# First loads of an eight-core decoder trunk: X's first tile in one piece, weights and X through GpSimd's queue in order of use

## What was changed

X's tile 0 becomes one load on SyncE instead of two. GpSimd waits for the small vector of constants (cvec) only, then issues weight loads 0 and 1, X tile 1, weight loads 2 and 3, and X tiles 2, 3 and 4, none of which waits for a landing. X tile 5 is loaded by SyncE when weight load 8 has landed. The constants (pooling, masks, gating weights, bias) are loaded behind weight load 12, and the mixer's first weights behind load 16, both formerly behind load 7. Two of the four squares of the first tile go to VectorE. In the scheduler the value matmuls get a slack of 1.5 us instead of 0.5, run 0 may take any of the eight PSUM banks for gate and up, and the estimated landings are others, so that the order on each engine may differ throughout the program.

```diff
--- before.py
+++ after.py
@@ -33,9 +33,10 @@
 HEAD_PERM = [0, 4, 1, 5, 2, 6, 3, 7]
 MASKV = -1.0e30
 
-X_LANDS = {(0, 0): 9.7, (0, 1): 12.5, (1, 0): 21.2, (1, 1): 23.7, (2, 0): 32.4, (2, 1): 35.0, (3, 1): 90.0, (4, 1): 96.0, (5, 1): 102.0}
-W_LANDS = {0: 15.5, 1: 18.5, 2: 26.7, 3: 29.7}
-HEAD_GATE = {0: (0, 0), 1: (0, 0), 2: (1, 0), 3: (1, 0)}
+X_LANDS = {0: 7.5, 1: 18.5, 2: 30.0, 3: 35.5, 4: 41.0, 5: 95.0}
+MASKLAG = 2.5
+PVLAG = 1.5
+W_LANDS = [11.0, 14.0, 21.5, 24.5]
 NFRONT = 6
 FILLS = 2
 SKEW = 2
@@ -214,6 +215,7 @@
 
     def take(self, owner, anywhere=False):
         h = Hold(self, owner)
+        h.careful = anywhere and owner.run.fast
         if anywhere:
             h.among = tuple(range(len(self.held)))
         return h
@@ -226,7 +228,7 @@
         more = self.lead.more
         if more is not None and more.given < hold.behind:
             return []
-        if more is not None and more.asked > more.given and len(hold.among) == 8:
+        if more is not None and more.asked > more.given and hold.careful:
             whole = [i for i in range(len(self.held)) if self.full[i] and
                      (self.held[i] is None or self.held[i].left == 0 or self.held[i].owner.kind not in ("qp", "qs"))]
             if len(whole) == 1:
@@ -242,6 +244,7 @@
         self.added = False
         self.among = ring.only
         self.behind = 0
+        self.careful = False
         self.ops = []
         self.left = 0
         self.place = -1
@@ -319,7 +322,7 @@
         self.half_old = None
         self.pt_old = None
         self.land = {k: Op(-1, "", "x", k, 0.0, [], [], [], fin=v) for k, v in X_LANDS.items()}
-        self.xw = {(b, k): self.land[tile_at(XTILES, b), k // 4 if b < 9 else 1] for b in range(NB) for k in range(8)}
+        self.xw = {(b, k): self.land[tile_at(XTILES, b)] for b in range(NB) for k in range(8)}
         self.runs = [Run(n=i, tiles=fast_tiles(r["b0"], r["b1"]) if i in FAST else split_tiles(r["b0"], r["b1"], 4),
                          fast=i in FAST, **r) for i, r in enumerate(RUNS)]
         self.mixers = [Mix(n=i, tiles=split_tiles(m["zb0"], m["zb1"]), otiles=split_tiles(m["ob0"], m["zb1"]), **m)
@@ -371,6 +374,9 @@
             sq.append(s)
 
         def square(s):
+            if nm.style == "direct" and ti == 0 and s.i % 2 == 1:
+                s.op = self.op("dve", "square", s, t_dve(2 * n), self.x_ops(a0, a1, (2 * s.i, 2 * s.i + 1)), [s.up])
+                return s.op
             s.op = self.op("act", "square", s, t_act(2 * n), self.x_ops(a0, a1, (2 * s.i, 2 * s.i + 1)), [s.up], lag=lag)
             return s.op
 
@@ -442,7 +448,6 @@
         gate = []
         if ld.n < 4:
             ld.gate = ld.n
-            gate = [self.land[HEAD_GATE[ld.n]]]
         self.fw_loads.append(ld)
         ld.op = self.op("pool", kind, ld, 0.57 if kind == "load_gu" else 0.76, gate, [ld.old], lag=0.5,
                         nbytes=128 * 4096 if kind == "load_gu" else 128 * G * 512)
@@ -453,7 +458,7 @@
         n = (a1 - a0) * 128
         u = Step("up", a0=a0, a1=a1, j=j, c=q, i=t, run=run, load=ld)
         g = Step("gate", a0=a0, a1=a1, j=j, c=q, i=t, run=run, load=ld, up=u)
-        fg, fu, st = self.fbank.take(g, run.fast), self.fbank.take(u, run.fast), (self.sts if run.fast and t == 2 else self.stm).take(u)
+        fg, fu, st = self.fbank.take(g, run.fast or run.n == 0), self.fbank.take(u, run.fast or run.n == 0), (self.sts if run.fast and t == 2 else self.stm).take(u)
         g.prevs, u.prevs = (fg, st), (fu, st, g)
         g.op = self.op("pe", "gate", g, t_mm(n, 8), self.h_ops(run.norm, a0, a1) + [ld.op], [fg, ld.old])
         u.op = self.op("pe", "up", u, t_mm(n, 8), self.h_ops(run.norm, a0, a1) + [ld.op], [fu, ld.old])
@@ -614,7 +619,7 @@
     def mw_load(self, m, kind, c):
         ld = Load(kind, 0, c=c, l=m.l)
         ld.old = self.mw.take(ld)
-        ld.op = self.op("pool", kind, ld, 0.57, [self.fw_loads[7].op], [ld.old], lag=0.3, nbytes=128 * 4096)
+        ld.op = self.op("pool", kind, ld, 0.57, [self.fw_loads[16].op], [ld.old], lag=0.3, nbytes=128 * 4096)
         return ld
 
     def z(self, s, ld, n, k=8):
@@ -729,7 +734,7 @@
         r = self.op("dve", "s_over", s, 0.18, [r], [sm])
         o = self.op("pool", "pnorm", s, t_pool(256), [o, r], [e, sm, pm])
         o = self.op("sp", "xpose", s, 1.2, [o], [pm, pt], xpose=True)
-        s.op = self.op("pool", "mask", s, 1.32, [o, self.masks], [pt], lag=2.5)
+        s.op = self.op("pool", "mask", s, 1.32, [o, self.masks], [pt], lag=MASKLAG)
         return s
 
     def pv(self, m, b, gi, units, bank):
@@ -739,7 +744,7 @@
         if gi == 0:
             bank.owner = s
         vs = [m.vc[i].op for i in (b - 1, b) if i in m.vc]
-        s.op = self.op("pe", "pv", s, t_mm(256, 4), [u.op for u in units] + vs, [u.prevs[4] for u in units] + [bank], lag=0.5)
+        s.op = self.op("pe", "pv", s, t_mm(256, 4), [u.op for u in units] + vs, [u.prevs[4] for u in units] + [bank], lag=PVLAG)
         if gi == 0:
             return
         ti = tile_at(m.tiles, b)
@@ -831,18 +836,18 @@
 
     def consts(self, l):
 
-        old, pools, sps = None, [self.fw_loads[7].op], []
+        old, pools, sps = None, [self.fw_loads[12].op], []
         if l == 1:
             m = self.mixers[1]
             pools = [m.gm[NB - 1].mm_op, m.pool[1, len(m.tiles) - 1].bd_op]
             sps = [m.gv[NB - 1].op, m.gm[NB - 1].op]
         o = self.op("pool", "consts", l, 3.0 if l == 0 else 2.0, pools, nbytes=200000)
         self.ws = self.op("pool", "tri", l, 2.0, [o])
-        self.vng = self.bias = self.op("sp", "consts", l, 0.2, sps, nbytes=262144) if l else self.land[5, 1]
+        self.vng = self.bias = self.op("sp", "consts", l, 0.2, sps, nbytes=262144) if l else self.land[5]
         if l == 0:
             self.masks = o
-            self.poolc = self.land[3, 1]
-            self.sink = self.pads = self.op("dve", "pads", 0, 3.2, [self.land[0, 0]])
+            self.poolc = self.land[5]
+            self.sink = self.pads = self.op("dve", "pads", 0, 3.2, [self.runs[0].norm.steps["scale", 2, 7]])
 
     def schedule(self):
 
@@ -931,7 +936,7 @@
                 dma[e] = max(dma[e], best + 1.5) + o.nbytes / 164e3
                 o.fin = dma[e] + 0.8
                 if isinstance(o.s, Load) and o.s.gate >= 0:
-                    o.fin = W_LANDS[o.s.gate]
+                    o.fin = dma[e] = W_LANDS[o.s.gate]
             else:
                 o.fin = best + length
             for h in o.holds:
...
@@ -1322,6 +1327,22 @@
             else:
                 q.wait_ge(free[p.kind], p)
 
+        def sqb_free(q, p):
+            if p is None:
+                return
+            if p.kind == "half":
+                q.wait_ge(ones_mm, p.norm.steps["ones", p.c])
+            elif p.norm.style == "acc":
+                q.wait_ge(sq_added, p.norm.steps["add%s" % ("01" if p.i < 2 else p.i), p.c])
+            else:
+                q.wait_ge(ones_mm, p.norm.steps["ones2", p.c, p.i])
+
+        def sq_ready(q, s):
+            if s.norm.style == "direct" and s.c == 0 and s.i % 2 == 1:
+                q.wait_ge(sq_two, s)
+            else:
+                q.wait_ge(sq_done, s)
+
         def eb_free(q, p):
             if p.kind == "p":
                 q.wait_ge(p_diff, p_last(p))
...
@@ -1964,6 +1975,14 @@
                                        in1=xs(s.a0, s.a1, s.d), op0=ALU.mult, op1=ALU.add).then_inc(
                                            x_added.sem, x_added.tick(s))
 
+            def square(s):
+                n = (s.a1 - s.a0) * 128
+                sqb_free(q, s.prev)
+                x_ready(q, s.norm.source, 2 * s.i + 1, s.a1 - 1)
+                v = X[:, s.a0:s.a1, 2 * s.i:2 * s.i + 2, :]
+                e.tensor_tensor(out=sqb[:, s.slot, :, 0:n].rearrange("p k (b t) -> p b k t", t=128), in0=v, in1=v,
+                                op=ALU.mult).then_inc(sq_two.sem, sq_two.tick(s))
+
             def recip(s):
                 n = (s.a1 - s.a0) * 128
                 q.wait_ge(root_done, (s.norm, s.c))
...
@@ -2167,8 +2188,10 @@
                                 q.wait_ge(m_done[k], u)
                         else:
                             q.wait_ge(down_mm, u)
-                if ld.gate >= 0:
-                    q.wait_ge(x_in[HEAD_GATE[ld.gate]], 0)
+
+            def load_x(i):
+                b0, b1 = XTILES[i]
+                e.dma_start(out=X[:, b0:b1, :, :], in_=xT_d[:, b0:b1, :, :]).then_inc(x_in[i].sem, x_in[i].tick(0, 16))
 
             def load_gu(ld):
                 fw_free(ld)
@@ -2188,7 +2211,7 @@
                     else:
                         q.wait_ge(z_mm, ld.old.users[-1])
                 else:
-                    q.wait_ge(fw_in[plan.fw_loads[7].slot], plan.fw_loads[7])
+                    q.wait_ge(fw_in[plan.fw_loads[16].slot], plan.fw_loads[16])
 
             def load_win(ld):
                 mw_free(ld)
@@ -2202,7 +2225,7 @@
 
             def consts(l):
```

(46 more changed lines are left out.)

## What the kernel has to compute

```python
def swiglu(h, w_gate, w_up, w_down):
    return (jax.nn.silu(h @ w_gate) * (h @ w_up)) @ w_down      # 1024 -> 2816 -> 1024

for l in range(2):
    x = x + 0.5 * swiglu(rms_norm(x, ffn1_norm[l]), ...)
    h = rms_norm(x, mix_norm[l])
    z = h @ w_in[l]                       # q, k, v, g_u, g_v, p_in
    # sliding-window attention (128, 8 heads, sinks), gated spatial mixing, causal mean pooling
    y = jnp.concatenate([y_attn, y_gmlp, y_pool], axis=-1)
    x = x + y @ w_out[l]
    x = x + 0.5 * swiglu(rms_norm(x, ffn2_norm[l]), ...)
return rms_norm(x, final_norm)
```

## Where the time went without the edit

| | us |
|---|---|
| time, median of 3 | 2365.44 (2364.63 to 2365.55) |
| time of the profiled execution | 2365.33 |
| its span, slowest core (core 5) | 2363.8 |
| spans of the other cores | 2349.6 to 2354.2 |
| PE busy on core 5 | 2285.5 (97%) |
| DVE, POOL, ACT busy | 1377.4, 1038.3, 905.6 |

### Profiler output for the unedited kernel

One profiled execution on the slowest core, in us unless ns is written; L12 is line 12 of the kernel. 1 busy time (PEld: TensorE's weight loads), 2 busy tenths in 40 slices (PEclk: granted clock), 3 DMA queues, 4 the chain that ended last, 5 costly groups with the idle time before them and its releaser, 6 DMA issues.

```text
span 2363.8 us, 43837 instructions; the slowest of 8 cores (2349.6 to 2363.8 us)
## 1 busy us (share of the span) xinstructions
PE 2285.5 (97%) x13349; PEld 1217.1 (51%) x13349; DVE 1377.4 (58%) x2758; ACT 905.6 (38%) x2067; POOL 1038.3 (44%) x1310
## 2 busy tenths in 40 slices
PE   5799999999999999999999999999999999999997
PEld 3466666556556445455555555554454644544444
DVE  4263374765673665864456445746666467587446
ACT  3141146443146342453225322464433544225324
POOL 0130032663132564465455544325733156437653
PEclk9899999999999999999999999999999999999999
DMA  5834444443444445444444444444454454347544
GB/s 117 171 63 68 68 68 72 79 79 54 67 73 81 72 78 87 75 65 79 69 77 68 70 74 76 67 83 81 79 83 77 65 93 78 55 80 148 86 74 112
DMA packets 112899, 189.81 MB, mean 80 GB/s; under 512 B 44320, under 2 KB 78240, under 8 KB 112288
## 3 DMA queue, kind: packets, MB, share of 16 engines
q0 software_dynamic: 66640, 159.93, 42.5%
q1 hardware_dynamic: 46032, 27.08, 4.4%
HBM read 329.83 MB, written 8.39 MB: 143 GB/s over the span
## 4 chain that ended last, share of the span: by engine, by line
PE 87%; DMA 7%; issue 2%; POOL 2%; ACT 1%; DVE 1%; SPq 0%; POOLq 0%; DVEq 0%; ACTq 0%
PE PS L1374 34%; PE PS L1416 23%; PE PS L1423 15%; PE PS L1489 5%; PE PS L1561 5%; DMA s_PTs<-s_Pm 3%; DMA s_FW<-wdn 2%; PE PS L1498 2%; PE PS L1513 1%; DMA s_X<-xT 1%; DMA s_FW<-wgu 1%; PE PS L1527 1%; PE PS L1394 0%; POOL s_Pm L2324 0%; POOL s_PTs L2333 0%
## 5 line engine op out<-in xcount | busy, mean ns | idle before, releaser
L1374 PE MATMUL PS<-s_H,s_FW 128*128 128x512 bf16 (+2 forms) x4992 | 900.4, 336 | 6.0 <-DMA s_FW<-wgu 5.8
L1416 PE MATMUL PS<-s_aT,s_FW 128*128 128x512 bf16 (+3 forms) x3600 | 680.6, 344 | 13.3 <-DMA s_FW<-wdn 12.0
L1374 PEld LDWEIGHTS PS<-s_H,s_FW 128*128 128x128 bf16 x4992 | 462.6, 98 | 407.2 <-issue 15.4
L1416 PEld LDWEIGHTS PS<-s_aT,s_FW 128*128 128x128 bf16 x3600 | 336.4, 98 | 322.5 <-issue 24.3
L1963 DVE SCALAR_TENSOR_TENSOR s_X<-PS,s_X 128x512 f32<-128x512 f32 (+3 forms) x656 | 380.3, 596 | 199.5 <-PE PS L1416 195.9
L1899 DVE TENSOR_TENSOR s_aT<-s_stm,PS 128x512 bf16<-128x512 f32 (+1 forms) x274 | 169.9, 621 | 169.4 <-PE PS L1374 147.3
L2180 POOL DMA_DIRECT2D s_FW<-wdn x128 | 94.8, 740 | 340.4 <-PE PS L1374 231.7
L2175 POOL DMA_DIRECT2D s_FW<-wgu x176 | 99.9, 568 | 316.1 <-PE PS L1416 198.4
L1699 ACT ACTIVATE s_sqb<-s_X 128x768 bf16<-128x768 f32 (+2 forms) x176 | 132.8, 775 | 265.0 <-DVE s_X L1963 119.9
L1644 ACT ACTIVATE s_stm<-PS 128x512 f32<-128x512 f32 (+1 forms) x198 | 110.8, 561 | 225.2 <-PE PS L1374 224.2
L1881 DVE SCALAR_TENSOR_TENSOR s_stm<-s_stm,PS 128x512 f32<-128x512 f32 (+1 forms) x198 | 126.9, 641 | 97.2 <-ACT s_stm L1644 95.0
(11 more groups left out here) (109 smaller groups left out, 2435.5 us busy)
## 6 DMA issues: line engine op xcount, KB each, us to landing
s_FW<-wgu POOLq DMA_DIRECT2D x176, 512.0 KB, 5.4
s_FW<-wdn POOLq DMA_DIRECT2D x64, 384.0 KB, 5.1
s_FW<-wdn POOLq DMA_DIRECT2D x64, 320.0 KB, 4.5
s_MW<-win POOLq DMA_DIRECT2D x24, 512.0 KB, 5.9
s_MW<-wout POOLq DMA_DIRECT2D x16, 512.0 KB, 5.2
s_X<-xT SPq DMA_DIRECT2D x6, 768.0 KB, 8.9
s_X<-xT SPq DMA_DIRECT2D x3, 1536.0 KB, 16.0
out<-s_X SPq DMA_DIRECT2D x6, 768.0 KB, 5.4
```

What stands on the lines that cost most here:

```text
L1374: ins = e.matmul(fb(s)[:, 0:n], lhsT=FW[:, s.load.slot, o + k * 128:o + (k + 1) * 128], rhs=H[:, k, s.a0 * 128:s.a1 * 128], start=k == 0, ...
L1416: ins = e.matmul(fb(s)[:, 0:n], lhsT=FW[:, s.load.slot, w0 + j * 128:w0 + (j + 1) * 128], rhs=aT[:, j, l0:l0 + n], start=j == 0, stop=j == ...
```

## Forecast, written ahead of the run

PE, busy for 97% of the span, was taken to bound the kernel. Start 5, weight wait 2, down weights 10 and value matmuls' slack 5 sum to 22 us: 2365.4 - 22 = 2343 us, range 2331 to 2357.

## Timing with the edit

Faster: a run takes 1.1% less time than it did.

| | before | after |
|---|---|---|
| time, median, us | 2365.44 | 2338.43 (2334.16 to 2342.29, 4 runs) |
| ratio after/before | | 0.9886, 95% interval 0.9858 to 0.9915 |
| time of the profiled execution | 2365.33 | 2342.29 |
| spans of the cores | 2349.6 to 2363.8 | 2324.2 to 2340.8 |

The kernel became 27 us faster. Some executions are slowed on one die or on both, at a lower granted clock; the times and ratios here leave them out, and where the profile is of such an execution (the slack alone raised in the kernel before) the medians are of the four cores of the other die. The time is that of the slowest core, and one core of the profiled execution (core 1, 2340.8 us) stands 10.8 us above the next, so the median of the eight cores' spans says more on causes: 2352.6 before, 2327.8 after, 24.8 us less.

What follows compares the result with a forecast made beforehand.

Steps and rivals of the forecast that it cites:

- the wait of PE for the first down weights: Down matmuls: 12.0 us of waiting plus 2.2 us of slow clock, of which 10 us were to be won.
- one X tile would stay near it: Loads near the down weights: two of three X tiles move to a stretch of idle DMA engines, only one stays.
- X's tiles first: Down weights queue behind three X tiles issued by SyncE at 77 us, together with constants and mixer weights.
- The slack of the value matmuls: Value matmuls wait 15.8 us for masks; 1 us more of planned slack should save about 5 us.
- the lower clock behind the long wait for down weights: 72 down matmuls after the wait took 14.04 us against 11.86 before: 2.2 us of slow clock, ending with the wait.
- The start: First weights issued at some 4 us instead of 9.9, half the first squares on VectorE: 5 us off the first 60.
- a weight wait: One wait of PE for weights after the first 60 us, to be won: 2 us.
- The fear that X's first tile would land later: X's tile 0 shares DMA engines with two weight loads; 8 us slower in the 2372 us case; chance of slower 0.05.

Runs made afterwards that it cites:

- run 0: Not a follow-up run but a part of the changed kernel's schedule: its gate and up may take any of the eight PSUM banks; not tried alone, no time measured.

## Afterwards

### Why the prediction was right, and where its terms were off

**Direction, size and main cause were right.** A gain of 22 us was forecast, to 2343 us, and 27 us were measured (2338.4 us, interval of the ratio 0.9858 to 0.9915). The main cause is the wait of PE for the first down weights, behind a burst of later loads (three X tiles, constants, the mixer's first weights) that all started when weight load 7 had landed. It was 8.6 to 12.2 us on every core and is 0 after the change; with it went a stretch of lower clock, 14.04 us for 72 matmuls against 11.86. With those loads put back into the changed kernel the wait was back at 9.1 to 12.9 us and the median core 16.5 us slower (2344.3 against 2327.8 us). The prediction took 10 us for this and said that one X tile would stay near it; the first down quarter became 13.4 us shorter, as nothing of the wait was left.

**What made that wait was told too simply.** The prediction named X's tiles first. With X's tiles 3 and 4 alone moved ahead the wait fell from 11.4 to 0.4 us; with constants and mixer weights alone moved back it fell to 0.1 us. Either is enough; the burst had to hold both. By time the X tiles alone gave 10 us (ratio 0.9956) and constants with mixer weights alone 13 us by the medians, 16 by the ratio (0.9931); the intervals overlap. In the kernel before, the down load that PE waited for took 28.6 us to land, behind five loads of GpSimd's queue and beside X's tiles on SyncE's. The two queues moved packets in equal number (133 and 135 in 6 us on the slowest core), and X's packets were some 13 times larger. Without X's tiles 3 and 4 the same load took 16.9 us.

**The slack of the value matmuls was mis-sized: 5 us forecast, about 8 us measured.** The prediction summed PE's waits for the masks and took a third of 15.8 us. Raising the slack from 0.5 to 1.5 us alone made the kernel before 8 us faster (ratio 0.9965, 0.9952 to 0.9978): PE's waits for masks fell from 13.1 to 3.7 us on the median core, by more than two thirds, not by one third. Taking it back in the changed kernel cost 8 us of time (2346.09 against 2338.43 us) and made the stretch behind the first downs 10.7 us longer on the median core, of which 5.8 us were waits. The rest is the clock: summed over windows of 2 us, its missing share cost 6.8 us on the median core against 1.7 in the changed kernel. In one such place a wait of 3.07 us was followed by 29 matmuls in 7.50 us, at a granted clock of 0.50, where 32 had taken 5.38 us. The prediction counted the lower clock behind the long wait for down weights, but not behind the short ones.

**The start was over-valued: 7 us forecast (5 in the first 60 us, 2 for a weight wait), 4.0 measured** at the first down matmul (80.1 to 76.1 us, medians of the cores). The fear that X's first tile would land later came true: the first squares began at 7.7 to 9.7 us on the eight cores before and at 10.4 to 12.5 after. The chain from there to the first gate matmul became shorter (8.6 us on every core, 8.9 to 11.7 before), with two of the four squares on VectorE and weights that were there in time, so that this matmul began at 16.7 to 21.2 us before and at 19.0 to 21.2 after: no gain. The gain came later, from X's further tiles and weights being there: with the waits on landings put back into the changed kernel (14 us slower in all) PE did 169 matmuls instead of 209 between 20 and 60 us, and the first down matmul came 8.5 us later. That difference is larger than the 4.0, perhaps because those gates waited for whole tiles of X and the old ones for halves; the old start, with half tiles, was not tried inside the changed kernel. On the whole time the start's share is hard to see: the kernel before with the slack alone (2353.2 to 2358.1 us) and the changed kernel with its later loads put back (2354.8 and 2358.4 us), which differ in the start and in run 0's banks, took about the same.

**The sum came nearer than its terms.** The start was taken 3 us too high, the wait for down weights and the slack about 3 us each too low, so part of the errors cancelled. Constants and mixer weights later gave 13 to 16 us and the slack 8 us, each alone on the kernel before: 21 to 24 of the 27 us, without anything new at the start, if the two add up, which was not tried. The free choice of banks for run 0 was not tried alone.

### What to carry to other kernels

A load that is needed much later can still cost 10 us (the mixer's first weights were issued at 78.7 us and first used at 338), if it is issued at the moment when a small load that the next matmuls need goes out, on any queue; look at what is issued in the 30 us ahead of a wait for a DMA, not only at the load that was late. If an engine that issues loads also waits for one of them, its later loads wait too (here GpSimd sat 10.62 us, until weight load 7 had landed, ahead of constants and the late down load), so put that work behind loads that are needed sooner. And reckon with the slow clock behind a wait of TensorE of about 3 us: here one of 3.07 us cost 5.7, while one of 2.95 us cost its length alone.

### What the runs showed of the hardware that was not expected

A wait of PE as short as 3.07 us was followed by more than 5 us at a granted clock of 0.50, the lower of the two levels (1.2 of 2.4 GHz), while a wait of 2.95 us on another core of the same kernel was followed by a granted clock of 1.00.

Two DMA queues with work at the same time moved packets in equal number and not bytes: 135 packets with 1.46 MB against 133 with 0.11 MB in 6 us. A queue of small packets gets a small share of the time beside one of large packets.

DMA engines that were busy throughout moved very different amounts: in the changed kernel with its later loads put back, 255 GB/s at a share of 1.03 from 76 to 90 us on core 2, when X's tiles went through SyncE's queue, and 145 GB/s at 1.05 from 90 to 95 us, when nearly all of the packets were of GpSimd's queue, whose weights are converted from f32 to bf16.

```profile
76.00:90.00 14.00, 11.04 (x68) 6.45 (x66) 6.76 (x13) 0.00 (x0) 2.46 (x4) 1.00 1.03 255
```
